# Expert steps of two engines: a dynamic loop against guarded copies, and another order for the gathered rows

### What does this kernel compute?

```python
def moe(h, router_w, router_b, w_gate, w_up, w_down):
    t = h.reshape(B * L, D)
    scores = jax.nn.sigmoid(jnp.dot(t, router_w, preferred_element_type=jnp.float32))
    sel = scores + router_b.astype(jnp.float32)
    ...
    a = jnp.einsum('td,edf->tef', t, w_gate)
    b = jnp.einsum('td,edf->tef', t, w_up)
    act = jax.nn.silu(a) * b * gates[:, :, None]
    return jnp.einsum('tef,efd->td', act, w_down).reshape(B, L, D)

def trunk_layer(x, cond, p, router_w, router_b, latent_ctx):
    ...
    x = x + gate2 * moe(h2, router_w, router_b, p['w_gate'], p['w_up'], p['w_down'])
    return x, ckv, kr
```

### What does the change do?

Four things change. On ScalarE and VectorE the dynamic loop over the later steps becomes nine copies of the step, each under a condition on the number of steps. The gathered rows of both layers get other places, and GpSimd waits for other events ahead of single gathers. At the layer boundary row factor 0 is computed behind the first of the six late gathers and not ahead of all. VectorE adds the rows of tile 0 in another order, in both layers. A store address is also built from a constant instead of a register.

```diff
             if l == 0:
-                return at(29696, D) if i == 1 else at(22528 + (i - 2) * D, D)
-            return at(12288 + (i - 1) * D, D)
+                return flat[:, 0:D] if i == 1 else lay[l].comb[i]
+            if i == 1:
+                return at(35840, D)
+            return at((i - 2) * D, D) if i < 6 else at(6144 + (i - 6) * D, D)
...
-                    act.dma_start(y_rows[bass.ds(n * P, P), :], yb).then_inc(b_st, 16)
+                    act.dma_start(y_rows[n * P:(n + 1) * P, :], yb).then_inc(b_st, 16)
...
-                for n in range(1, NSTEP_MIN - 2):
+                for n in range(1, NSTEP_MIN - 1):
                     part = step(n, part, False)
-                with act.Fori(NSTEP_MIN - 2, n_more) as i:
-                    step(i, part_place(i), False)
+                for n in range(NSTEP_MIN - 1, NSTEP - 1):
+                    with act.If(n_more > n):
+                        step(n, part_place(n), False)
                 step(n_more, part_place(n_more), True)
...
-                reached(used, used_in(before, 5))
                 pool.wait_ge(e_idx, l + 1)
                 for t in EARLY[l]:
-                    if t == 2:
-                        reached(used, used_in(n_steps, 3))
                     for w in range(2):
+                        i = 2 * EARLY[l].index(t) + w
+                        if i == 1 and l + 1 == DEPTH:
+                            pool.wait_ge(keep_out, 16 * DEPTH)
+                        if i == (1 if l == 0 else 2):
+                            reached(used, used_in(n_steps, 3))
+                        if i == 2 and l == 0:
+                            reached(used, used_in(n_steps, 5))
                         rows(early_rows_of(l, t, w), slot_e, t, w)
                 if l + 1 < DEPTH:
-                    row_rs(0, l + 1)
                     reached(b_end, 16)
                     for t in range(len(EARLY[l]), NT):
                         for w in range(2):
                             rows(vw.comb[2 * t + w], slot_i, t, w)
+                            if t == len(EARLY[l]) and w == 0:
+                                row_rs(0, l + 1)
...
                     evac_low(0)
+                    link(add_last(l - 1, 0))
                     link(add_early(l - 1, 0, 0))
-                    link(add_early(l - 1, 0, 1))
-                    add_last(l - 1, 0).then_inc(c_x, 1)
+                    add_early(l - 1, 0, 1).then_inc(c_x, 1)
...
                     if last and l + 1 == DEPTH:
                         link(add_early(l, 0, 0))
-                        link(add_early(l, 0, 1))
...
             l = DEPTH - 1
-            link(add_early(l, 1, 0))
             for t in range(NT):
-                if t > 1:
+                if t > 0:
                     link(add_early(l, t, 0))
-                if t > 0 and t not in DIAG[l]:
+                if t not in DIAG[l]:
                     link(add_early(l, t, 1))
                 add_last(l, t).then_inc(c_x, 1)
```

### Where does the old version spend its time?

The page is one execution under the profiler, slowest core; times in us unless marked ns, Lnnn a source line. Parts: engine busy times, 40 slices in busy tenths (PEclk is TensorE's granted clock), DMA queues, the critical chain, the costliest instruction groups (busy, mean ns, idle before and its releaser), DMA issues.

```text
span 1068.5 us, 20677 instructions
## 1 busy us (share of the span) xinstructions
PE 1016.5 (95%) x7322; PEld 551.9 (52%) x7323; DVE 622.7 (58%) x1318; ACT 399.8 (37%) x810; POOL 206.0 (19%) x309
## 2 busy tenths in 40 slices
PE   4999999999999889999999999999999988999987
PEld 0666555554544454555456665555654445455442
DVE  0334455656535886666574545576734687776657
ACT  0332214444311126666443222444521114666550
POOL 0123458000000010010142435800000001000012
PEclk9999999999999999999999999999999999999998
DMA  8960006687801579999980000477250169999937
GB/s 348 372 184 1 1 0 221 270 301 262 320 20 40 196 283 409 418 418 411 373 296 6 1 0 1 189 287 285 84 214 20 40 222 358 421 416 418 407 139 255
DMA packets 71620, 237.90 MB, mean 223 GB/s; under 512 B 12193, under 2 KB 27569, under 8 KB 57217
## 3 DMA queue, kind: packets, MB, share of 16 engines
q1 hardware_dynamic: 59600, 195.36, 47.6%
q0 software_dynamic: 6480, 23.60, 6.0%
q10 hardware_dynamic: 5472, 18.12, 4.2%
HBM read 211.53 MB, written 25.53 MB: 222 GB/s over the span
## 4 chain that ended last, share of the span: by engine, by line
PE 80%; DMA 7%; DVE 6%; issue 3%; SPq 1%; POOL 1%; ACT 1%; DVEq 1%; another core or an unknown queue 1%; ACTq 0%; POOLq 0%
PE pair L1084 13%; PE bank L1166 11%; PE pair L801 8%; PE pair L1193 7%; PE pair L816 6%; PE pair L934 5%; DMA big<-w_down 4%; PE pair L833 4%; PE bank L711 4%; PE bank L850 4%; PE bank L970 3%; PE bank L949 3%; DMA big<-ada_w 2%; PE bank L785 2%; PE pair L1132 2%
## 5 line engine op out<-in xcount | busy, mean ns | idle before, releaser
L1166 PE MATMUL bank<-big,actT 128*32 (+2 forms) x1168 | 178.9, 380 | 4.6 <-DVE big L2293 2.0
L1499 ACT ACTIVATE actT<-big 128x1024 f32 x138 | 144.3, 1055 | 72.0 <-PE bank L1166 26.6
L1166 PE MATMUL bank<-actT 128*32 128x256 f32 x1840 | 165.0, 380 | 0.0
L1084 PE MATMUL pair<-big,actT 128*128 128x512 f32 x320 | 142.7, 598 | 0.0
L1166 PEld LDWEIGHTS bank<-big,actT 128*32 128x32 f32 (+1 forms) x1168 | 98.8, 114 | 83.1 <-issue 24.7
L801 PE MATMUL pair<-big,actT 128*128 128x384 f32 (+1 forms) x320 | 95.1, 453 | 0.2 <-ACT actT L1256 0.2
L1084 PEld LDWEIGHTS pair<-big,actT 128*128 128x128 f32 x320 | 59.0, 190 | 67.8 <-issue 67.6
L1193 PE MATMUL pair<-big 128*32 (+2 forms) x384 | 92.8, 605 | 0.7 <-ACT big L1514 0.7
L2024 DVE TENSOR_REDUCE mx<-pair 128x1 f32<-128x640 f32 x64 | 52.7, 823 | 65.2 <-PE pair L935 65.1
L1166 PEld LDWEIGHTS bank<-actT 128*32 128x32 f32 x1840 | 86.3, 110 | 0.0
L1193 PE MATMUL pair<-actT,big 128*32 128x512 f32 x368 | 85.2, 606 | 0.0
(11 more groups left out here) (303 smaller groups left out, 1627.5 us busy)
## 6 DMA issues: line engine op xcount, KB each, us to landing
big<-ada_w SPq DMA_DIRECT2D x48, 1024.0 KB, 6.9
big<-w_gate SPq DMA_DIRECT2D x32, 1024.0 KB
big<-w_up SPq DMA_DIRECT2D x32, 1024.0 KB
big<-w_down SPq DMA_DIRECT2D x32, 1024.0 KB
y_rows<-big ACTq DMA_DIRECT2D x24, 512.0 KB, 6.8
big<-w_out SPq DMA_DIRECT2D x4, 2048.0 KB, 10.0
big<-mod_rows SPq DMA_DIRECT2D x16, 512.0 KB, 7.0
h_rows<-big ACTq DMA_DIRECT2D x10, 512.0 KB, 2.7
```

The source lines that it names most:

```text
L1084: m = mm(dst, actT[:, k, t * P:(t + 1) * P], vw.wo[n][:, k, :], start=(k == order[0]), stop=(k == order[-1]))
L1166: m = mm(dst[lo:lo + m_, 0:DE], xgT[:, k, lo:lo + m_], weights(c, k % 4 * DE, DE), start=(k == 0), stop=(k == DC - 1), tile_position=(0, l ...
L1499: f(parts[1][i % 3], slot[:, i * PIECE:(i + 1) * PIECE], ACT.Copy).then_inc(w_a, 1)
```

### How long did it take before?

| what | value |
|---|---|
| profiled execution | 1070.29 us |
| its span | 1068.5 us |
| TensorE busy | 1016.5 us, 95% of the span |
| VectorE busy | 622.7 us, 58% |
| ScalarE busy | 399.8 us, 37% |
| GpSimd busy | 206.0 us, 19% |
| mean DMA rate | 223 GB/s |
| granted TensorE clock, mean | 0.993 of full speed |
| row gathers L1681 (one a step, both layers) | 25 |
| result stores to y_rows | 24 |

### What was predicted before the run?

TensorE, busy for 95% of the span, was taken as the bound. Loop exit less VectorE tail -3.0 us, layer boundary -1.0 us and skips +2.5 us summed to -1.5 us, so 1069 us, range 1062 to 1077 us.

### Faster or slower?

New time over old: 1.0055, so slower.

The changed kernel takes 1077.74 us (median of 20 runs, 1075.22 to 1085.27) against 1072.26 us of the kernel before (20 runs). The ratio is 1.0055, with a 95% interval of 1.0041 to 1.0068: about 5.9 us slower. The profiled execution of the changed kernel has a span of 1079.4 us and lies above its median, so the two profiles differ by 10.9 us, more than the medians do. Lines after the change stand 2 to 8 lines lower (L2337 is now L2345, L1166 is L1168, L1811 is L1819, L1703 is L1706).

What follows compares the result with a forecast made beforehand.

Steps and rivals of the forecast that it cites:

- the gain set against it: Last expert step of layer 1: up to 4.3 us back without VectorE's loop exit, net -3.0 us after the tail.
- The skips over unused copies: ScalarE and VectorE jump over 13 unused step bodies in two layers: one late instruction supply, partly hidden, about +2.5 us.
- The loop's exit: VectorE's 4.96 us idle before layer 1's last-step product read as instructions not at hand; unrolling returns up to 4.3 us.
- The layer boundary: Between layers, GpSimd's first gather issued ahead of row factor 0 brings row factor 1 forward by about 1 us: -1 us.
- The longer VectorE tail: First last-layer addition, moved behind the last product, costs 1.3 us of serial VectorE tail; it had filled an idle gap.
- The strongest way to the other side: Two gaps behind the skips in every layer, 19.8 us less 4.0 us won: 1086 us; slower by over 1% given 0.15.

### Why was the prediction wrong?

The prediction said 1069 us, 1.5 us faster than the 1070.29 us it started from, in a range of 1062 to 1077 us. Measured were 1077.74 us, 0.55% slower than before. The main cause of the slower time is the passing over guarded copies that this data doesn't use: with the dynamic loops put back and all else of the change kept, the kernel took 1067.91 us; with the guarded copies alone put into the kernel before, 1075.91 us (1.0049). The step that failed is the price of these skips, about 8 to 10 us where +2.5 us was taken, and the gain set against it was read from a wait that had another cause.

**The skips over unused copies, taken as +2.5 us: right in kind, mis-sized.** I had expected one late supply of instructions in one of the two layers, partly hidden. It comes in both, and on both engines. Each copy stands behind a guard, a compare-and-branch. In the changed kernel's trace ScalarE stands still for 4.50 us in the middle of its seven failing guards in layer 0, and for 2.40 us behind the six of layer 1; VectorE does so for 4.8 and 2.0 us behind its last failing guards. TensorE waits 5.0 and 2.7 us for the weight copies behind. Then it runs with a granted clock of 0.61 over the next 4.40 us in layer 0 and 0.54 over 3.50 us in layer 1. The last expert step of the two layers, from VectorE's product that ends the step before to the first half of its own, took 18.5 and 16.4 us, and 12.1 and 14.7 us with the loops put back, a difference of about 8 us in the profiles. The medians of the two kernels differ by 9.8 us. That is the size of the term, more than three times the 2.5 us. It varies from profile to profile: with nine copies the last step of layer 0 took 18.0 to 21.4 us in five profiles of this kernel and its variants. Little was hidden: TensorE had used up the parts that were copied ahead, and both engines that copy more were late at once.

What sets the price was separated. With three guarded copies, of which one is skipped in layer 0, there was no gap and the kernel took 1067.05 us. With nine copies and a single jump over all that are left the gaps stayed (4.03 us on VectorE in layer 0, 3.64 us on ScalarE in layer 1) and the kernel took 1079.39 us. So what counts is how much code lies between, and not the number of jumps. From how many bodies on it costs something wasn't measured; one body cost nothing, six and seven did. Nor were the length of the code and its position varied apart.

The DMA views show packets of instructions. Over the whole execution the queue q14 has 34 of them before and 42 after, 36 with three copies and 42 again with the single jump. Two fall into the stretch of ScalarE's gap in layer 0 of the changed kernel (524 to 529 us):

```profile
q14 instruction: 2, 0.02, 0.8%
```

Two also fall into its gap of 2.40 us in layer 1 and into each of the two gaps of the single jump. In the kernel before none falls between 519 and 526 us, when the engines leave their loops in layer 0 and begin the last step, and with three copies none falls between ScalarE's store and its next weight copy there (521.66 to 524.41 us). So the engines stand still while instructions are being brought in. For which engine a packet is no row says, so that the gap is a fetch of the target's code is read from this coincidence.

The Trainium skill, "Runtime: NRT & Kernel Launch", section "Instruction fetch mechanics", says that a taken branch whose target is outside the two code pages at hand has to wait for a DMA fetch of the target's page. The runs agree: no gap behind a skip of one body, 4.50 us within a row of seven, with two packets of instructions landing in it.

The Trainium skill, "Advanced Engine Details and Errata", section "Control Flow Timing", gives about 108 ns for a compare-and-branch. In this trace it is a little more, and that is what counts here: where no gap comes between, failing guards mostly stand 0.14 to 0.18 us apart on ScalarE, so seven of them are about 1 us by themselves.

**The loop's exit, taken as 4.3 us that come back: wrong cause.** In the kernel before, VectorE stood idle for 4.96 us ahead of its first product of the last step of layer 1, and the prediction took this for VectorE's own instructions coming late behind its loop. But the gap stood three weight copies behind the exit, and in layer 0 VectorE passed the same exit with 0.23 us of idle time ahead of the next copy and 0.97 us ahead of the product. What the product waited for was TensorE. Rows of TensorE in the kernel before:

```profile
1037.79 0.39 PE L1166 MATMUL bank<-actT 128*32 128x256 f32 x3
1042.47 0.69 PE L1176 MATMUL bank<-cst,big 128*128 128x128 f32 x2 [4.29 <-DVE big L2337]
```

Behind its last product L1166 of a step TensorE raises an event (the semaphore `used`), and VectorE's product L2337 waits for it. By the semaphore events in the trace it came 0.42 us after the start of that product in the steps ahead. Here the product started at 1037.81 us and the event came at 1042.11 us, 4.30 us later; VectorE's product began at 1042.13 us. The profile's word for the releaser is remote, which says only that it was not matched to an instruction. With the loops put back and the rest of the change kept, the event came after 1.33 us and VectorE's gap was 1.99 us; with three guarded copies and no loop at all 1.42 and 1.92 us. So the 4.3 us were a delay of TensorE's own event and not the price of VectorE leaving a loop. Why TensorE was late there is not shown. In the changed kernel this wait did go, but 2.7 us for ScalarE came ahead of it, and the last step of layer 1 was only 1.8 us shorter.

The wait also lent its length, 4.96 us, to the skips as the price of one late supply of instructions. That the gap measured there, 4.50 us, is near to it is luck.

**The layer boundary, taken as -1 us: not won.** From the first half of the last product of layer 0 to row tile 1 of the next layer it was 19.6 us before, 19.9 us with the loops put back, and 21.8 us after the change. I had overlooked that the first late gather needs the last store to land, which took 8.15 us in the changed kernel; putting row factor 0 behind that gather made VectorE idle 6.14 us for it. That was no main cost: with row factor 0 computed first again the idle time fell to 2.16 us and the kernel took 1078.36 us, no faster, since the six gathers hold back row factor 1 all the same.

**The longer VectorE tail, taken as +1.3 us: right in kind, but smaller.** From the first half of the last step's product to the end of VectorE's last addition it was 16.5 us before and 17.05 us with the loops put back, 0.5 us more. In the changed kernel it was 18.4 us, with 0.94 us of it a wait for the last gathered rows: GpSimd's gathers had been held up by the late last step.

**What is left of the change without the guards is a small gain.** With the loops put back it was 0.9964 (0.9945 to 0.9984) of the kernel before. In the profiles this is in the last step of layer 1, 14.7 us instead of 18.2 us, and there mostly in TensorE's event, which came 1.33 us instead of 4.30 us after the last product. The guarded copies alone, put into the kernel before, also made that delay go: TensorE's wait for VectorE's product was 0.4 us. So they cost 0.49% there, a net of the skips less this delay, and 0.9% against the kernel that has the rest of the change and the loops. There is one profile of the kernel before, so whether its delay comes in every execution is open.

The strongest way to the other side, two gaps in a row in each layer and 1086 us, had the right kind of cost. It was one gap in each layer on each engine, and the two engines' gaps lay side by side.

### What carries over to other kernels?

Writing a data-dependent loop out as guarded copies isn't free where the data leave many copies unused: here each engine with the copies stood still once in each layer on its way to the code behind six or seven unused ones. Keep the unused copies few, or keep the loop where its back edge costs little, as here (0.2 to 0.5 us of idle time on VectorE). And before a gap behind a loop is put down to the loop, look whether the same exit elsewhere in the trace has it too, and which engine raises the event that the first instruction behind the gap waits for.

### What did the runs show of the hardware?

A loop's back edge and exit were cheap on VectorE (0.23 us at the exit in layer 0), and getting past six or seven unused bodies was dear (2.40 to 4.50 us on ScalarE, each time with two packets of instructions landing in the gap). One long jump was no cheaper than a row of short ones: ScalarE stood idle for 7.13 and 5.55 us ahead of its next copy with the one, and for 7.67 and 5.38 us with the other. The gap of 4.50 us came while the DMA share was about 1 (1.08 from 521 to 526 us), the one of 2.40 us at 0.28; whether busy DMA queues make it longer was not tested. And a stall of TensorE was dearer than its length: behind one of 4.60 us the granted clock was 0.61 over 4.40 us, and 32 products took 3.40 us instead of 1.93 us.
